# Parameter columns and constants in one transfer, and two 0/1 matrices made by VectorE

## The chip, the cores and the metric

The kernel runs on the 8 cores of one Trainium2 chip. Each core has TensorE (PE), VectorE (DVE), ScalarE (ACT), GpSimd (POOL) and SyncE (SP, which only issues transfers), and 16 DMA engines. All cores run the same program on their own 64 of the 512 positions, and none waits for another. The time is that of the slowest core in device microseconds; three runs of the kernel before gave 263.46, 263.52 and 260.94, median 263.46 us.

## What is computed

One decoder layer over 512 positions, width 1024, in float32. Cut to what matters here:

```
mod = silu(c) @ w_ada + b_ada                      # six vectors: shift, scale, gate, twice
h = rmsnorm(x, g_mix) * (1 + sc_m) + sh_m
proj = h @ w_in                                    # queries, keys, values of two head groups
k_cmp = rmsnorm(compress(kc, ...), k_norm_cmp)     # 8 + 8 heads; the second group has three branches
x = x + gt_m * (concat(o_a, o_b) @ w_out)
h = rmsnorm(x, g_ffn) * (1 + sc_f) + sh_f
x = x + gt_f * ((silu(gate) * up) @ w_down)        # gate, up = split(h @ w_gu), hidden width 2816
```

## The kernel before

The program is written out by hand, one instruction list per engine; the lists meet only in semaphores. Each core computes keys and values for all 512 positions and queries, attention output and FFN for its own 64.

**The order of the work.** TensorE's list is: bias by distance (L1060), the sum of squares of x (L1067), the first product of the adaLN weights (`rows`, L1048), the reciprocal norms spread over the partitions (L1074), the first adaLN vector turned into columns (`columns`, L1055), and then three projection phases of eight steps each (L1114 and L1093), attention (from L1323), output projection (L1316), FFN up (L1395) and FFN down (L1418).

**Weights.** Nearly all of them pass once through rings of 1 MB slots (`main`, `ring_a`, `ringe`, `ringz`, `ringm`, ...), and through `wraw` in pairs for the key and value weights. SP issues them in one fixed order and waits, where a slot is to be used again, for the engine that frees it (`main_used` by TensorE, `w_lo` by VectorE, `ffn_used`). GpSimd issues the later adaLN weights.

**The start of SP's list** (L340 to L376): `xs` in four transfers of 512 KB with `par` behind the first; then the first slot of `main`, the constants `shp`, the first pair of `wraw`, more of `main`. SP's next free slot of `main` after the first four is given by TensorE's first `rows`.

**Small data.** Two SBUF tensors hold what is neither weight nor activation:

- `par`, 128 x 87 words, from `cols`: the vector c, biases, gains, position columns, masks per block. Readers: ScalarE's Silu (L505), VectorE's `bg` and `gv` (L742, L745), later `am` and `sh` (L764, L766) and others.
- `shp`, 128 x 417 words, from `shc`: the identity (128 columns), `blk1` (1 where two indices lie in the same half of 64), `pairm` (1 where two indices agree modulo 64), a mask of 32 columns, and the column `sel`. TensorE waits for it once, at L1071, ahead of the first use of the identity (L1074). `blk1` is used once at L1306 (third projection phase), `pairm` once at L1365 (behind the output projection); the mask at L976.

**ScalarE's start** (L502 to L515): it issues the two small tables `relS` and `onehS`, waits for `par`, does Silu, one Sqrt of a constant that brings the other function table in, and then eight squares of `xs`, two for each transfer; from the fifth on each also waits for VectorE's addition four back. **VectorE's start** (L741 to L754): it waits for `par`, makes `bg` and `gv`, and adds up the squares.

Of the kernel before, what the change touches and what calls it, by code (L numbers as in the profile page):

```python
# [26 lines left out]
P = 128  # L27
# [37 lines left out]
C_BLK = C_FAR + 8  # L65
N_COLS = C_BLK + 8
G_QA, G_KA, G_QB, G_KSL, G_KWN, G_KCMP = range(6)
S_ID, S_BLK, S_PAIR, S_MASK = 0, 128, 256, 384
S_SEL = S_MASK + NC
S_W = S_SEL + 1  # L70
V_GTM, V_SCF, V_SHF, V_GTF = range(4)


# [2 lines left out]
    return bass.AP(ap.tensor, ap.offset + off, [list(ap.ap[0])] + dims)  # L76


def layer(nc, xT, cols, shc, oneh, rel, off, gain, ada_e, ada_p, wkv1, wkv2, wq, w1, wo, gu0, gu1, dn, dl,
          wgl, w2, out):  # L80


# [2 lines left out]
    with ExitStack() as top:  # L85
# [6 lines left out]
        ps = [top.enter_context(nc.psum_tensor(f"ps{i}", [P, 512], F32)) for i in range(8)]  # L92


        par = sb("par", [P, N_COLS])
        shp = sb("shp", [P, S_W])
        ident, blk1 = shp[:, S_ID:S_ID + P], shp[:, S_BLK:S_BLK + P]
        pairm = shp[:, S_PAIR:S_PAIR + P]
        ones = sb("ones", [P, TOK])
        eps = sb("eps", [P, 1])  # L100
        silc = sb("silc", [P, KD])
# [69 lines left out]
        with ExitStack() as c:  # L171
# [28 lines left out]
        mrow = mixT[:, 0:4, :].rearrange("p k t -> p (k t)")  # L200

        grow = mixT[:, :, :].rearrange("p k t -> p (k t)")
        sel = shp[:, S_SEL:S_SEL + 1]
        tb = lambda k: buf4[:, k % 4, :]


# [5 lines left out]
        late_slot = lambda h: ada_slot(h // 2)[:, D * (h % 2):D * (h % 2) + D]  # L212
        late_sem = lambda h: (s_al[h // 2], 16) if h < 8 else (s_ap[h // 2 % 4], 16 * (h // 8))

        s_par, s_shc, s_rel, s_gl, s_w2, s_off, s_gff, s_bvd = map(
            sem, "par_in shc_in rel_in gl_in w2_in offs_in gff_in bias_dram".split())
        s_x = [sem(f"x{i}_in") for i in range(4)]
        s_al = [sem(f"ada_l{i}_in") for i in range(4)]
        s_ap = [sem(f"ada_p{i}_in") for i in range(4)]
# [118 lines left out]
        @block.sync  # L338
        def _(sp):
            for i in range(4):  # L340
                sp.dma_start(xs[:, 2 * i:2 * i + 2, :], xT[i]).then_inc(s_x[i], 16)
                if i == 0:
                    sp.dma_start(par[:, :], cols).then_inc(s_par, 16)

            def keyval(p):
                if p == KD // 2:

                    sp.wait_ge(s_bvp, 1)
                elif p >= 2:
                    sp.wait_ge(s_wlo, pair_free(p))  # L350
                sp.dma_start(pair_slot(p), wkv1[p] if p < KD // 2 else wkv2[p - KD // 2]).then_inc(raw_sem(2 * p)[0], 16)

            def mainw(j):
                if j >= 4:
                    sp.wait_ge(s_used, j - 3)
                src = ada_e[j] if j < I_Q else wq[j - I_Q] if j < I_C else w1[j - I_C] if j < I_O else wo[j - I_O]
                sp.dma_start(main[:, main_slot(j), :], src).then_inc(s_m[main_slot(j)], 16)

            def next_offset(v):

                sp.wait_ge(s_lc, KD * (v - 1) + 1)
                offset(v)

            def offset(v):
                sp.dma_start(offs[0:1, :], off[v:v + 1, :]).then_inc(s_off, 16)

            mainw(0)
            sp.dma_start(shp[:, :], shc).then_inc(s_shc, 16)
            keyval(0)
            mainw(1)  # L370
            sp.wait_ge(s_init, 1)
            offset(0)
            for kk in range(2, KD):
                mainw(kk)
                if kk % 2 == 0:
                    keyval(kk // 2)  # L376
            keyval(KD // 2)
            for j in range(4):
                mainw(I_Q + j)
                if j == 0:  # L380
                    next_offset(1)
                else:
                    keyval(KD // 2 + j)
            for j in range(4):
                mainw(I_C + j)
                if j == 2:
                    next_offset(2)
                if j % 2 == 0:
                    keyval(KD + j // 2)
            keyval(KD + 2)  # L390
            keyval(KD + 3)
            for j in range(4):
                mainw(I_O + j)
                if j == 2:
                    next_offset(3)

            def ffn(f):
                kind, i = order_f[f % NS]
                if f >= NS:
                    sp.wait_ge(s_fu, f - NS + 1)  # L400
                elif kind == "w":
                    sp.wait_ge(s_used, I_O + 1 + i)
                elif kind in "ae":

                    sp.wait_ge(s_lc, 26 + 2 * i + 4 * (kind == "e"))
                elif kind == "z":

                    sp.wait_ge(s_pw, N_KV if i % 2 else 2 * KD + 4)
                elif kind == "c" and i == 0:
                    sp.wait_ge(s_kc, 1)  # L410
                elif kind == "m":

                    sp.wait_ge(*((s_pvA, 1), (s_S, 4), (s_L, 4))[i])
                elif kind == "n":

                    sp.wait_ge(*((s_pvB, 1), (s_L, 12), (s_S, 12))[i])
                if f < N_F - 1:
                    sp.dma_start(f_slot(f), f_src(f)).then_inc(f_sem(f)[0], 16)
                else:
                    for i, s_ in enumerate((f_sem(f)[0], s_last)):  # L420
                        sp.dma_start(f_slot(f)[:, D * i:D * i + D], dl[i]).then_inc(s_, 16)

            for f in range(N_F):
                ffn(f)
            result(sp, 0)
            sp.wait_ge(s_out, 64)
# [311 lines left out]
        def _(dve):  # L738
            STT = nc.vector.scalar_tensor_tensor
            TT = nc.vector.tensor_tensor  # L740
            dve.wait_ge(s_par, 16)  # L741
            nc.vector.tensor_scalar(bg[:, :], par[:, C_BSC:C_BSC + KD], 1.0, None, ALU.add).then_inc(s_pre, 1)  # L742
            g_ = lambda i: par[:, C_GAIN + i:C_GAIN + i + 1]
            for v, (q, k) in enumerate(((G_QA, G_KA), (G_QB, G_KSL), (G_QB, G_KWN), (G_QB, G_KCMP))):
# [224 lines left out]
            for t in range(12):  # L969
                normalise(t)  # L970
                if t + 2 < 12:
                    logits(t + 2)
                if t == 1:
                    dve.wait_ge(s_sc, 1)
                    link(TT(cm[:, :, :], MISC[:, 0:P].rearrange("p (r n) -> p r n", n=NC),
                            view(shp[:, S_MASK:S_MASK + NC], [[0, 4], [1, NC]]), ALU.add))  # L976
                    link(nc.vector.tensor_reduce(small[:, 32:36], cm[:, :, :], AXX, ALU.max))
                    TT(cm[:, :, :], cm[:, :, :], view(small[:, 32:33], [[1, 4], [0, NC]]), ALU.subtract
                       ).then_inc(s_cm, 1)
                if t == 3:  # L980
                    dve.wait_ge(s_cx, 1)
                    link(nc.vector.tensor_reduce(small[:, 36:40], cm[:, :, :], AXX, ALU.add))
                    link(nc.vector.reciprocal(small[:, 40:44], small[:, 36:40]))

                    link(STT(small[:, 44:48], gate[:, 0:4], par[:, C_VALID:C_VALID + 1], small[:, 40:44],
                             ALU.mult, ALU.mult))
                    TT(cm[:, :, :], cm[:, :, :], view(small[:, 44:45], [[1, 4], [0, NC]]), ALU.mult
                       ).then_inc(s_pc, 1)
                if t == 5:
                    dve.wait_ge(s_pcT, 1)  # L990
                    for r in range(4):
                        i = nc.vector.tensor_copy(pcbd[32 * r:32 * r + 32, r, :], MISC[32 * r:32 * r + 32, P:2 * P])
                    i.then_inc(s_pce, 1)
                if t in (0, 2):
                    late(22 + t // 2)
                if t == 4:
                    mod_late(V_SHF, ADA)
# [40 lines left out]
        def _(pe):  # L1038
# [29 lines left out]
            mm.then_inc(s_ssp, 1)  # L1068
            pe.wait_ge(s_silc, 1)
            rows(0)  # L1070
            pe.wait_ge(s_shc, 16)  # L1071
            pe.wait_ge(s_xrec, 1)
            for i in range(4):
                mm = MM(ps[3][:, P * i:P * i + P], view(xst[:, 1, i:i + 1], [[0, P]]), ident, start=True, stop=True)  # L1074
# [208 lines left out]
            for kk in range(KD):  # L1283
# [13 lines left out]
                elif kk == 4:  # L1297
                    pe.wait_ge(s_gelu, 1)
                    for ht in range(2):
                        mm = nc.tensor.transpose(MISC[:, P * ht:P * ht + P], hidn[:, P * ht:P * ht + P], ident)  # L1300
                    mm.then_inc(s_hT, 1)
                elif kk == 5:
                    compressed()
                elif kk == 6:
                    pe.wait_ge(s_kce, 2)
                    MM(MISC[:, 416:416 + NC], blk1, kcw[:, 2, :], start=True, stop=True).then_inc(s_kcs, 1)  # L1306

            def project(half):
# [130 lines left out]
                down(N_HID - 1, b, D * b + HALF).then_inc(s_y, 1)  # L1439


def shape_constants(core):
    shc = np.zeros((P, S_W), np.float32)
    i = np.arange(P)
    shc[:, S_ID:S_ID + P] = np.eye(P)
    shc[:, S_BLK:S_BLK + P] = i[:, None] // 64 == i // 64
    shc[:, S_PAIR:S_PAIR + P] = i[:, None] % 64 == i % 64
    first = (TOK * (core + 1) + CS * np.arange(NC)) % SEQ
    q = TOK * core + i % 64
    hidden = (first + CL - 1 > q[:, None]) | (first + CL > SEQ)  # L1450
    shc[:, S_MASK:S_MASK + NC] = np.where(hidden, NEG, 0.0)
    shc[::32, S_SEL] = 1.0
    return shc, (~hidden.all(axis=1)).astype(np.float32)


def buckets_by_distance():
# [101 lines left out]
```

## Time and profile before

| | us |
|---|---|
| median of three runs | 263.46 |
| lowest, highest | 260.94, 263.52 |
| the profiled execution | 260.9 |
| its span on core 2, the slowest | 258.8 |
| spans of the other cores | 256.7 to 258.7 |

| engine of core 2 | busy us | share | instructions |
|---|---|---|---|
| PE | 224.5 | 87% | 1380 |
| DVE | 124.8 | 48% | 224 |
| ACT | 90.5 | 35% | 181 |
| POOL | 25.8 | 10% | 42 |

All times of the profile are microseconds from the first instruction of the core. Busy time is the union of an engine's instructions; DMA share is the mean busy share of the 16 DMA engines (packets of two queues that overlap can bring it over 1 in a short stretch), and GB/s what they moved. A transfer is shown by the issue on its queue (SPq, ACTq, POOLq), with KB and the time from issue to landing. In brackets or behind "<-" stands what ended an idle time. Here DMA is nearly always busy and TensorE mostly: which of them sets the end is not to be read from shares, but from the waits in the tail.

### The profile page before, as it was taken

What the parts mean: (1) busy time and instruction counts of PE and PEld (TensorE: products, weight loads), DVE (VectorE), ACT (ScalarE), POOL (GpSimd) and SP (SyncE); (2) the same over time, 40 slices, a digit from 0 to 9 for tenths busy, and PEclk for the clock granted to TensorE, in tenths of its full rate; (3) what the DMA queues carried; (4) which work ended last, traced back from release to release, by engine and by line L of the source; (5) the groups of instructions that cost most, each with busy time, mean ns of one, the idle gap of its engine ahead of it and who ended that gap; (6) DMA issues with size and microseconds to landing.
All of it is one profiled execution on the core that took longest, in us unless ns stands there. A gap on an engine that the chain in (4) does not pass through costs nothing.

```text
span 258.8 us, 3509 instructions; the slowest of 8 cores (256.7 to 258.8 us)
## 1 busy us (share of the span) xinstructions
PE 224.5 (87%) x1380; PEld 133.9 (52%) x1380; DVE 124.8 (48%) x224; ACT 90.5 (35%) x181; POOL 25.8 (10%) x42
## 2 busy tenths in 40 slices
PE   3287939999989999989999877799999999997674
PEld 0066617777855468846578454244333334584342
DVE  0636626776736675757456598740596101010002
ACT  5614122223583218695531864644130000000000
POOL 3013000000320460520000000000000000000000
PEclk9999989999999999999999999889999999999999
DMA  7999999999999989999999999999999999999981
GB/s 167 321 319 318 356 315 359 340 326 336 349 307 320 346 303 335 329 337 322 328 318 343 323 343 339 346 341 349 338 341 351 339 334 333 356 313 337 333 318 53
DMA packets 13716, 83.35 MB, mean 322 GB/s; under 512 B 1933, under 2 KB 2606, under 8 KB 4996
## 3 DMA queue, kind: packets, MB, share of 16 engines
q1 hardware_dynamic: 10536, 65.42, 75.1%
q0 software_dynamic: 2624, 17.30, 20.3%
q10 hardware_dynamic: 540, 0.40, 0.6%
q8 instruction: 11, 0.18, 0.3%
q14 instruction: 5, 0.04, 0.0%
HBM read 82.79 MB, written 0.33 MB: 321 GB/s over the span
## 4 chain that ended last, share of the span: by engine, by line
PE 61%; DMA 24%; DVE 5%; ACT 3%; issue 3%; SPq 2%; DVEq 0%
PE ps L1093 23%; DMA main<-dn_dram 13%; DMA main<-ada_e_dram 11%; PE ps L1395 11%; PE ps L1114 3%; PE ps L1104 3%; PE ps L1263 3%; PE ps L1316 3%; PE ps L1169 2%; PE ps L1048 2%; PE ps L1180 2%; PE ps L1201 2%; PE ps L1212 1%; PE ps L1418 1%; DVE L L948 1%
## 5 line engine op out<-in xcount | busy, mean ns | idle before, releaser
L1093 PE MATMUL ps<-whi,hhi 128*128 128x512 f32 x96 | 40.3, 420 | 1.2 <-ACT VB L643 1.2
L1093 PE MATMUL ps<-whi,hlo 128*128 128x512 f32 x96 | 37.9, 394 | 0.0
L1093 PE MATMUL ps<-wlo,hhi 128*128 128x512 f32 x96 | 37.7, 393 | 0.0
L525 ACT ACTIVATE whi<-wraw 128x512 fp32r<-128x512 f32 (+1 forms) x20 | 14.1, 711 | 36.2 <-PE ps L1093 27.4
L1093 PEld LDWEIGHTS ps<-whi,hhi 128*128 128x128 f32 x96 | 18.3, 190 | 12.3 <-issue 6.5
L784 DVE TENSOR_TENSOR wlo<-wraw,whi 128x512 fp32r<-128x512 f32 (+1 forms) x20 | 16.4, 820 | 16.4 <-ACT whi L525 16.4
L1093 PEld LDWEIGHTS ps<-whi,hlo 128*128 128x128 f32 x96 | 18.2, 189 | 4.2
L1093 PEld LDWEIGHTS ps<-wlo,hhi 128*128 128x128 f32 x96 | 18.3, 190 | 3.2
L802 DVE SCALAR_TENSOR_TENSOR acc_l<-ring_a,silc,acc_l 128x1024 f32<-128x1024 f32 x12 | 17.4, 1450 | 0.5
L1026 DVE TENSOR_TENSOR actn<-ps,sil 128x512 f32<-128x512 f32 (+1 forms) x3 | 1.9, 646 | 29.3 <-ACT sil L730 29.3
L802 DVE SCALAR_TENSOR_TENSOR acc_l<-ringe,silc,acc_l 128x1024 f32<-128x1024 f32 x12 | 15.4, 1281 | 0.7 <-DMA ringe<-ada_p_dram 0.2
L1048 PE MATMUL ps<-main,silc 128*32 128x256 f32 x128 | 10.3, 447 | 5.4 <-DMA main<-ada_e_dram 5.4
L1033 DVE TENSOR_TENSOR h<-ps,mod 128x256 f32<-128x256 f32 x2 | 0.8, 422 | 24.4 <-PE ps L1418 24.4
L1180 PE MATMUL ps<-shp,L 128*128 128x128 f32 x48 | 8.1, 298 | 4.5 <-DVE L L962 2.5
L686 ACT ACTIVATE PT<-ps 128x512 f32<-128x512 f32 x12 | 7.1, 597 | 13.3 <-PE ps L1180 13.2
L730 ACT ACTIVATE sil<-ps 128x512 f32<-128x512 f32 (+1 forms) x3 | 1.7, 562 | 27.4 <-PE ps L1395 27.4
L1180 PEld LDWEIGHTS ps<-shp,L 128*128 128x128 f32 x48 | 5.3, 147 | 11.4 <-DVE L L964 4.5
L1395 PE MATMUL ps<-ringz,xof 128*64 128x512 f32 (+3 forms) x56 | 11.1, 534 | 0.1
L536 ACT ACTIVATE hhi<-buf,sh 128x512 fp32r<-128x512 f32 x8 | 5.8, 722 | 8.8 <-DVE buf L774 8.8
L1104 PE MATMUL ps<-main,ho 128*64 128x512 f32 x32 | 7.7, 604 | 1.3 <-ACT VA L552 1.3
L1048 PEld LDWEIGHTS ps<-main,silc 128*32 128x32 f32 x128 | 3.7, 121 | 9.7 <-DMA main<-ada_e_dram 6.3
L679 ACT ACTIVATE L<-L,nmx 128x512 f32<-128x512 f32 x12 | 8.6, 713 | 0.0
(207 smaller groups left out, 377.4 us busy)
## 6 DMA issues: line engine op xcount, KB each, us to landing
main<-ada_e_dram SPq DMA_DIRECT2D x8, 1024.0 KB, 20.2
ring_a<-ada_p_dram POOLq DMA_DIRECT2D x8, 1024.0 KB, 12.1
ringe<-ada_p_dram POOLq DMA_DIRECT2D x6, 1024.0 KB, 12.1
ringz<-gu_dram SPq DMA_DIRECT2D x6, 1024.0 KB, 20.8
main<-wq_dram SPq DMA_DIRECT2D x4, 1024.0 KB, 18.7
main<-w_dram SPq DMA_DIRECT2D x4, 1024.0 KB, 10.6
main<-wo_dram SPq DMA_DIRECT2D x4, 1024.0 KB, 10.7
main<-gu_dram SPq DMA_DIRECT2D x4, 1024.0 KB, 16.9
```

What stands on the lines that cost most here:

```text
L525: nc.scalar.activation(split(0, w), raw_slot(w), ACT.Copy).then_inc(s_whi, 1)
L679: nc.scalar.activation(l_, l_, ACT.Exp, bias=nmx[:, t:t + 1], scale=-1.0, accum_out=sums[:, t:t + 1]).then_inc(s_E, 1)
L784: TT(split(1, w), raw_slot(w), split(0, w).bitcast(F32), ALU.subtract).then_inc(s_wlo, 1)
L802: ins = STT(acc_l[:, :], w_, s_, acc_l[:, :], ALU.mult, ALU.add)
L1048: mm = MM(MISC[q:q + 32, 256:512], view(silc[:, k:k + 1], [[0, 32]]), main[:, main_slot(e), 256 * k:256 * k + 256], start=(k < 4), stop=(k ...
L1093: mm = MM(bank[:, :], H[h][:, kk, P * t:P * t + P], split(p, w)[:, c0:c0 + 512], start=(kk == 0 and i == 0), stop=(kk == KD - 1 and i == 2))
L1104: mm = MM(Q_BANK[64 * a:64 * a + 64, :], ho[:, kk, :], main[:, main_slot(I_Q + j), c:c + HALF], start=(kk == 0), stop=(kk == KD - 1))
L1114: mm = MM(ps[b][:, :], split(w, kk)[:, P * b:P * b + P], H[h][:, kk, :], start=(kk == 0 and i == 0), stop=(kk == KD - 1 and i == 2))
L1180: mm = nc.tensor.transpose(T_BANK[t % 2][:, P * j:P * j + P], L[:, t % 4, P * j:P * j + P], ident)
L1263: mm = MM(MISC[64 * kv:64 * kv + 64, 0:256], R[:, kv, c, :, :].rearrange("p g n -> p (g n)"), main[:, main_slot(I_C + j), 512 * c4 + 256 * ...
L1316: mm = MM(O_BANK[64 * a:64 * a + 64, :], mixT[:, kk, :], main[:, main_slot(j), c:c + HALF], start=(kk == 0), stop=(kk == KD - 1))
L1395: mm = MM(ps[1 + 2 * (s % 2) + b][64 * a:64 * a + 64, at - lo:at - lo + n], h2T[:, kk, :], f_slot(f)[:, c:c + n], start=(kk == 0), stop=(k ...
```

## The change

`cols` becomes 128 x 256 words (1 KB rows) and holds, behind its 87 columns, the identity, the mask and `sel`. It is still SP's second transfer. The transfer of `shc` behind the first slot of `main` is gone, and the tensor `shp` too. `blk1` and `pairm` lie in a new tensor `grp` that VectorE fills: four clears of 64 x 64 for `blk1` ahead of its wait for `par`, and two additions of 128 x 64, identity's left half plus its right half, for the two halves of `pairm`. The semaphore `groups_set` takes the place of `shc_in`; TensorE waits for `par` at the old place and for `groups_set` ahead of the use of `blk1`. All other tensors keep their place in SBUF.

```diff
@@ -65,9 +65,10 @@
 G_QA, G_KA, G_QB, G_KSL, G_KWN, G_KCMP = range(6)
-S_ID, S_BLK, S_PAIR, S_MASK = 0, 128, 256, 384
+S_ID = N_COLS
+S_MASK = S_ID + P
 S_SEL = S_MASK + NC
-S_W = S_SEL + 1
+PAR_W = 256
 V_GTM, V_SCF, V_SHF, V_GTF = range(4)
@@ -76,7 +77,7 @@
 
-def layer(nc, xT, cols, shc, oneh, rel, off, gain, ada_e, ada_p, wkv1, wkv2, wq, w1, wo, gu0, gu1, dn, dl,
+def layer(nc, xT, cols, oneh, rel, off, gain, ada_e, ada_p, wkv1, wkv2, wq, w1, wo, gu0, gu1, dn, dl,
           wgl, w2, out):
@@ -92,10 +93,9 @@
 
-        par = sb("par", [P, N_COLS])
-        shp = sb("shp", [P, S_W])
-        ident, blk1 = shp[:, S_ID:S_ID + P], shp[:, S_BLK:S_BLK + P]
-        pairm = shp[:, S_PAIR:S_PAIR + P]
+        par = sb("par", [P, PAR_W])
+        grp = sb("grp", [P, 2 * P])
+        ident, blk1, pairm = par[:, S_ID:S_ID + P], grp[:, 0:P], grp[:, P:2 * P]
         ones = sb("ones", [P, TOK])
@@ -200,7 +200,7 @@
         grow = mixT[:, :, :].rearrange("p k t -> p (k t)")
-        sel = shp[:, S_SEL:S_SEL + 1]
+        sel = par[:, S_SEL:S_SEL + 1]
         tb = lambda k: buf4[:, k % 4, :]
@@ -212,8 +212,8 @@
 
-        s_par, s_shc, s_rel, s_gl, s_w2, s_off, s_gff, s_bvd = map(
-            sem, "par_in shc_in rel_in gl_in w2_in offs_in gff_in bias_dram".split())
+        s_par, s_grp, s_rel, s_gl, s_w2, s_off, s_gff, s_bvd = map(
+            sem, "par_in groups_set rel_in gl_in w2_in offs_in gff_in bias_dram".split())
         s_x = [sem(f"x{i}_in") for i in range(4)]
@@ -365,7 +365,6 @@
             mainw(0)
-            sp.dma_start(shp[:, :], shc).then_inc(s_shc, 16)
             keyval(0)
@@ -738,7 +737,13 @@
             TT = nc.vector.tensor_tensor
+            for a in range(2):
+                for b in range(2):
+                    nc.vector.memset(blk1[64 * a:64 * a + 64, 64 * b:64 * b + 64], 1.0 if a == b else 0.0)
             dve.wait_ge(s_par, 16)
+            for b in range(2):
+                i = TT(pairm[:, 64 * b:64 * b + 64], ident[:, 0:64], ident[:, 64:P], ALU.add)
+            i.then_inc(s_grp, 1)
             nc.vector.tensor_scalar(bg[:, :], par[:, C_BSC:C_BSC + KD], 1.0, None, ALU.add).then_inc(s_pre, 1)
@@ -973,7 +978,7 @@
                     link(TT(cm[:, :, :], MISC[:, 0:P].rearrange("p (r n) -> p r n", n=NC),
-                            view(shp[:, S_MASK:S_MASK + NC], [[0, 4], [1, NC]]), ALU.add))
+                            view(par[:, S_MASK:S_MASK + NC], [[0, 4], [1, NC]]), ALU.add))
                     link(nc.vector.tensor_reduce(small[:, 32:36], cm[:, :, :], AXX, ALU.max))
@@ -1068,7 +1073,7 @@
             rows(0)
-            pe.wait_ge(s_shc, 16)
+            pe.wait_ge(s_par, 16)
             pe.wait_ge(s_xrec, 1)
@@ -1303,6 +1308,7 @@
                     pe.wait_ge(s_kce, 2)
+                    pe.wait_ge(s_grp, 1)
                     MM(MISC[:, 416:416 + NC], blk1, kcw[:, 2, :], start=True, stop=True).then_inc(s_kcs, 1)
@@ -1439,18 +1445,15 @@
 
-def shape_constants(core):
-    shc = np.zeros((P, S_W), np.float32)
+def shape_constants(core, par):
     i = np.arange(P)
-    shc[:, S_ID:S_ID + P] = np.eye(P)
-    shc[:, S_BLK:S_BLK + P] = i[:, None] // 64 == i // 64
-    shc[:, S_PAIR:S_PAIR + P] = i[:, None] % 64 == i % 64
+    par[:, S_ID:S_ID + P] = np.eye(P)
     first = (TOK * (core + 1) + CS * np.arange(NC)) % SEQ
     q = TOK * core + i % 64
     hidden = (first + CL - 1 > q[:, None]) | (first + CL > SEQ)
-    shc[:, S_MASK:S_MASK + NC] = np.where(hidden, NEG, 0.0)
-    shc[::32, S_SEL] = 1.0
-    return shc, (~hidden.all(axis=1)).astype(np.float32)
+    par[:, S_MASK:S_MASK + NC] = np.where(hidden, NEG, 0.0)
+    par[::32, S_SEL] = 1.0
+    return (~hidden.all(axis=1)).astype(np.float32)
 
@@ -1516,7 +1519,7 @@
     b = a["b_ada"][0].reshape(6, D)
-    cols = np.zeros((P, N_COLS), np.float32)
+    cols = np.zeros((P, PAR_W), np.float32)
     cols[:, C_C:C_C + KD] = col(a["c"][0])
@@ -1538,15 +1541,14 @@
     for core in range(NCORES):
-        shc, valid = shape_constants(core)
         mine = cols.copy()
-        mine[:, C_VALID] = valid
+        mine[:, C_VALID] = shape_constants(core, mine)
 
         blocks = (core + 8 - np.arange(8)) % 8
         mine[:, C_BLK:C_BLK + 8] = np.where(blocks > core, NEG, 0.0)
         maps.append({f"{k}_dram": v for k, v in dict(
             xT=np.ascontiguousarray(np.roll(xrows, -TOK * (core + 1), 2).reshape(P, 4, 2, SEQ).transpose(1, 0, 2, 3)),
-            cols=mine, shc=shc, **shared).items()})
+            cols=mine, **shared).items()})
 
     nc = _bacc.Bacc("TRN2", target_bir_lowering=False, num_devices=1, dynamic_dma_scratch_size=2048)
     args = [nc.dram_tensor(n, v.shape, mybir.dt.from_np(v.dtype), kind="ExternalInput").ap()

```

What stands on the queues and engines: the start of SP's list before, with the transfers' destination, source and shape:

```order
1 L341 DMA xs<-xT_dram 128x1024
2 L343 DMA par<-cols_dram 128x87
3 L341 DMA xs<-xT_dram 128x1024 x3
4 L357 DMA main<-ada_e_dram 128x2048
5 L368 DMA shp<-shc_dram 128x417
6 L351 DMA wraw<-wkv_dram 128x1536
7 L357 DMA main<-ada_e_dram 128x2048
```

and of the change:

```order
1 L341 DMA xs<-xT_dram 128x1024
2 L343 DMA par<-cols_dram 128x256
3 L341 DMA xs<-xT_dram 128x1024 x3
4 L357 DMA main<-ada_e_dram 128x2048
5 L351 DMA wraw<-wkv_dram 128x1536
6 L357 DMA main<-ada_e_dram 128x2048
```

The second transfer is wider, the one of `shp` is gone, and all behind it stand one place earlier.

VectorE's start before, up to the additions of squares (`rsb`):

```order
1 L742 TENSOR_SCALAR bg<-par 128x8 [waits par_in]
2 L745 SCALAR_TENSOR_TENSOR gv<-par 128x1 x4
3 L751 TENSOR_TENSOR rsb<-buf 128x512 [waits xsq]
4 L754 TENSOR_TENSOR rsb<-rsb,buf 128x512 [waits xsq_added,xsq] x6
5 L841 RECIPROCAL xst<-xst 128x4 [waits xstd,pre_done,silc_done]
```

and of the change:

```order
1 L742 MEMSET grp 64x64 x4
2 L745 TENSOR_TENSOR grp<-par 128x64 [waits par_in]
3 L745 TENSOR_TENSOR grp<-par 128x64
4 L747 TENSOR_SCALAR bg<-par 128x8
5 L750 SCALAR_TENSOR_TENSOR gv<-par 128x1 x4
6 L756 TENSOR_TENSOR rsb<-buf 128x512 [waits xsq]
```

Four clears stand ahead of the wait for `par`, and two additions between that wait and `bg`. TensorE's list has the same instructions in the same order; where it read `shp` it reads `par` or `grp`.

## Rows read from the trace of the kernel before

**Rows 1.** The page's head: span and transfers of core 2.
```profile
span 258.8 us, 3509 instructions; the slowest of 8 cores (256.7 to 258.8 us)
...
DMA packets 13716, 83.35 MB, mean 322 GB/s; under 512 B 1933, under 2 KB 2606, under 8 KB 4996
```
**Rows 2.** Windows, core 2: stretch, busy PE, PEld, DVE, ACT, POOL; PEclk, DMA share, GB/s.
```profile
0.00:3.00 3.00, 0.00 (x0) 0.00 (x0) 0.00 (x0) 1.23 (x1) 2.21 (x9) 1.00 0.41 122
3.00:6.00 3.00, 1.63 (x4) 0.47 (x5) 0.44 (x5) 1.59 (x4) 0.00 (x0) 1.00 1.00 195
6.00:12.00 6.00, 1.94 (x5) 0.38 (x3) 3.46 (x5) 4.44 (x9) 0.00 (x0) 1.00 1.03 319
12.00:17.00 5.00, 3.26 (x24) 2.37 (x24) 1.56 (x4) 0.46 (x2) 0.00 (x0) 1.00 0.99 298
17.00:251.00 234.00, 214.02 (x1322) 128.49 (x1316) 117.70 (x207) 82.83 (x168) 23.61 (x33) 0.99 0.99 335
```
**Rows 3.** The same windows of core 0 (first three rows) and of core 7.
```profile
3.00:6.00 3.00, 0.00 (x0) 0.00 (x0) 0.06 (x1) 0.10 (x2) 0.00 (x0) 1.00 1.03 245
6.00:12.00 6.00, 3.57 (x8) 0.84 (x8) 3.16 (x10) 5.87 (x11) 0.00 (x0) 1.00 0.98 300
...
17.00:251.00 234.00, 217.58 (x1346) 130.45 (x1340) 119.97 (x207) 82.93 (x168) 23.70 (x33) 0.99 0.99 337
...
3.00:6.00 3.00, 1.32 (x4) 0.42 (x5) 0.44 (x5) 1.52 (x4) 0.00 (x0) 1.00 1.05 197
6.00:12.00 6.00, 2.25 (x6) 0.42 (x4) 2.82 (x5) 3.81 (x8) 0.00 (x0) 1.00 0.97 303
...
17.00:251.00 234.00, 213.85 (x1328) 127.77 (x1320) 119.56 (x207) 83.03 (x168) 23.82 (x33) 1.00 0.99 336
```
**Rows 4.** Waits, core 2, 230 to 256 us: total, times, longest.
```profile
PE ps L1418 <- DMA ringn<-dn_dram: 2.9, 2, 1.7
PE ps L1418 <- DMA ringm<-dn_dram: 2.5, 3, 1.4
...
PE ps L1418 <- DMA main<-dn_dram: 0.7, 1, 0.7
```
**Rows 5.** Chain that ended last, core 2, from 210 us: start, us, what.
```profile
217.94 33.62 DMA main<-dn_dram
```
**Rows 6.** DMA issues, core 2: queue, count, KB each, us to landing.
```profile
main<-w_dram SPq DMA_DIRECT2D x4, 1024.0 KB, 10.6
...
shp<-shc_dram SPq DMA_DIRECT2D x1, 208.5 KB, 12.0
```
**Rows 7.** Timeline, SP, core 2: start, us, line, transfer.
```profile
3.59 1.10 SPq L368 DMA_DIRECT2D shp<-shc_dram  x1
...
7.65 10.18 SPq L357 DMA_DIRECT2D main<-ada_e_dram  x2
```
**Rows 8.** DMA in 12 to 16 us: core 2 (two rows), then core 6.
```profile
DMA packets 294, 1.13 MB, mean 282 GB/s; under 512 B 32, under 2 KB 160, under 8 KB 250
...
q1 hardware_dynamic: 294, 1.13, 97.5%
...
DMA packets 322, 1.34 MB, mean 334 GB/s; under 512 B 33, under 2 KB 161, under 8 KB 256
```
**Rows 9.** DMA, core 2, 3.6 to 4.0 us (three rows; q1 SP, q10 ACT), 4.0 to 4.6.
```profile
DMA packets 148, 0.11 MB, mean 268 GB/s; under 512 B 107, under 2 KB 136, under 8 KB 148
...
q1 hardware_dynamic: 108, 0.08, 225.8%
q10 hardware_dynamic: 40, 0.03, 22.4%
...
DMA packets 4, 0.02 MB, mean 27 GB/s; under 512 B 0, under 2 KB 0, under 8 KB 4
```
**Rows 10.** Timeline, GpSimd, core 2: start, us, line, operation.
```profile
0.75 0.15 POOL L430 MEMSET ones<- 128x64 f32 x1 [0.29 <-POOLq L1551]
```
**Rows 11.** Timeline, VectorE, core 2; idle time and its releaser in brackets.
```profile
4.43 0.17 DVE L742 TENSOR_SCALAR bg<-par 128x8 f32<-128x8 f32 x1 [4.43 <-DMA par<-cols_dram]
...
7.30 0.69 DVE L751 TENSOR_TENSOR rsb<-buf 128x512 f32<-128x512 f32 x1 [2.43 <-ACT buf L515]
```
**Rows 12.** ScalarE: timeline of core 6; by lines, core 2, 0 to 20 us.
```profile
7.02 0.21 ACT L505 ACTIVATE silc<-par 128x8 f32<-128x8 f32 x1 [3.96 <-DMA par<-cols_dram]
...
L515 ACT ACTIVATE buf<-xs 128x512 f32<-128x512 f32 x8 | 4.6, 619 | 1.6 <-DMA xs<-xT_dram 1.6
```

## The prediction

> **What bounds the kernel now.** I first read the head of the page: core 2 ends last with a span of 258.8 us, the others lie between 256.7 and that [rows 1]. The run with this profile took 260.9 us, so 2.1 us lie around the span. The three times of before are 263.46, 263.52 and 260.94; the profiled run agrees with the lowest. I work out a difference against 260.9 and put it on the median, 263.46.
>
> Then come the transfers. The kernel moves 83.35 MB [rows 1]. Cut into stages, the DMA engines of core 2 are busy 0.99 of the time from 17 to 251 us, at 335 GB/s; before that they are slower, 122 GB/s up to 3 us, 195 up to 6, 319 up to 12 and 298 up to 17 us [rows 2]. Cores 0 and 7 have 337 and 336 GB/s in the long stretch [rows 3], as the other five. TensorE is busy 214 of the 234 us there [rows 2], so either could set the end. The tail decides: behind 230 us TensorE waits six times for down-projection weights, 2.9 + 2.5 + 0.7 = 6.1 us in all [rows 4]. The chain ends in the same way, with 33.62 us of a transfer issued at 217.94 [rows 5] that was simply queued. **The kernel ends when its stream of bytes ends, plus about 7 us** (251.6 to 258.8), and TensorE could come up to 6.1 us later without moving it. A microsecond less of stream, anywhere, is a microsecond less at the end, as long as the queue never runs dry. It doesn't: even the loads of the compression weights, the quickest of 1 MB, take 10.6 us from issue to landing [rows 6], against 3.1 us that 1.05 MB needs at 335 GB/s, so 7.5 us of queue stand ahead of them.
>
> **The change, part by part.**
>
> *Bytes.* Before, `par` is 128 x 87 words and `shp` 128 x 417: 44.5 + 213.5 = 258.0 KB. After, one transfer of 128 x 256 words, 131.1 KB. So 127.0 KB less; at 335 GB/s that is 0.38 us. This is the floor of the gain, if rows of any length cost only their bytes.
>
> *What `shp` costs in the stream.* It is issued at 3.59 and lands 12.0 us later, at 15.6 us [rows 6, 7]. Its 128 rows of 1668 B are found in the stretch 12 to 16 us: of 294 packets there 128 lie between 512 B and 2 KB (160 less 32). The rate is 282 GB/s in core 2 and 334 in core 6 [rows 8], the ends of the eight cores, whose mean is 316. Against 335 that is 19 x 4 = 76 KB not moved, 0.23 us. With its bytes (213.5 KB, 0.64 us) the transfer costs **0.87 us** as I take it; 0.64 us at least, and with core 2's own 282 GB/s 0.64 + 0.63 = 1.27 us.
>
> *What `par` costs.* In 3 to 6 us core 2 moved 195 GB/s where 6 to 12 us had 319 [rows 2]: 124 x 3 = 372 KB, 1.17 us lost. Core 0 has 245 and 300, core 7 197 and 303 [rows 3]; the means over the eight are 215 and 306, so 273 KB or 0.9 us. Inside it, 3.6 to 4.0 us of core 2 holds 107 packets under 512 B, nearly all of them the 348 B rows of `par`; the SP queue's 108 packets there took 2.258 x 16 x 0.4 us / 108 = 134 ns each, while the ACT queue's 40 (mostly the 1 KB rows of the one-hot table) took 36 ns each. But packets overlap there (a share over 2), the rate was 268 GB/s, and the real hole comes behind: 4.0 to 4.6 us with 4 packets and 27 GB/s [rows 9]. So rows of 1 KB give back between nothing and 0.9 us; the trace doesn't say which, and I take the middle, **0.45 us**. The 87 KB that `par` grows by cost 0.28 us at 306 GB/s.
>
> The Trainium skill ("DMA: Bandwidth & Descriptors", Specifications) asks for at least 512 B per transfer for full rate and says that below it the engine does a read-modify-write. By that alone the new rows are rid of the whole 0.9 us, and the sum below would be 1.5 instead of 1.04; the 134 ns against 36 ns agree in direction, the 268 GB/s in the same 0.4 us don't.
>
> *Sum:* 0.87 + 0.45 - 0.28 = **1.04 us** less stream. Bounds: 0.38 (bytes alone) and 1.27 + 0.9 - 0.28 = 1.9 us.
>
> *SP's issues.* `shp` took 1.10 us of SP, and everything behind it is issued that much earlier. I cost that at nothing: it only lengthens the queue. By 7.65 us, where SP stops for a free slot [rows 7], it has issued 2048 KB of `xs`, four slots of `main`, two of `wraw`, 208.5, 43.5 and 4 KB, 8.1 MB; by 17 us 0.37 + 0.59 + 1.91 + 1.49 = 4.36 MB are moved [rows 2]. The other 3.8 MB last 11 us, to about 28 us, and the next slot is freed at about 17.8 us (7.65 + 10.18, two issues and the wait between them [rows 7]). The order listing shows that no other transfer changes place.
>
> *VectorE.* Four clears of 64 x 64 go ahead of its first wait. GpSimd's clear of 64 columns took 0.15 us [rows 10]; four are 0.6 us, at most 1 us, in the 4.43 us that VectorE waits for `par` anyway. Then two sums of 128 x 64 stand between the landing of `par` and `bg`. The nearest rows are `bg` itself, 0.17 us for 8 columns, and 0.69 us for 512 columns [rows 11]; by columns that is 0.23 each, 0.46 us together, between 0.34 and 1.38 us. They lie in the 2.43 us in which VectorE waits for ScalarE's squares [rows 11], and ScalarE waits for nothing of VectorE's until its fifth square. If the sums took over 1.2 us each the cover would be gone, and each microsecond more would delay the sum of squares; TensorE's 6.1 us at the tail come behind that.
>
> *The waits.* TensorE's wait for `shp`, over at 15.6 us, becomes one for `par`, which lands in the first microseconds; the identity's first use stands behind the sum of all eight squares and the first row products, and no wait of TensorE's for `shp` is in the profile, so neither is felt. The new wait for the two group matrices stands in the third projection phase, over a hundred microseconds behind the sums.
>
> *Where `par` starts the compute.* In core 6 ScalarE waits for `par` until 7.02 us; in core 2 VectorE gets it at 4.43, and the squares then wait 1.6 us for `xs` [rows 11, 12]. Cores 0, 3 and 5 are like core 6. There 0.28 us more bytes or faster rows move the compute by tenths, which the 6.1 us at the tail take up.
>
> **The rivals.** A change under 1% (2.6 us) is about what a measurement of this kernel can't tell from none; its own three times differ by that.
> - *A, forecast (0.62):* 263.46 - 1.04 = 262.4 us; with the bounds 261.6 to 263.1.
> - *B, nothing arrives (0.19):* the stream is limited by what all cores draw together, not by its own packets, and the slow start is start-up that stays. Then the 0.38 us of bytes come, less what hides in the slow start: 263.3 us. For it speaks that all cores have the same 335 to 337 GB/s [rows 2, 3]; against it the dip at 12 to 16 us just where the 1668 B rows are.
> - *C, a fixed price for each transfer (0.15):* the 0.6 us hole stands while SP issues `shp` for 1.10 us [rows 7, 9]. If both transfers bring such a hole, core 2 gets its whole 1.17 us back, and 0.87 + 0.6 for `shp`, less 0.28: 2.36 us, 261.1 us. Against it: at the rows of `shp` the share stays at 0.975 [rows 8]. The Trainium skill ("DMA: Bandwidth & Descriptors", Anatomy of one DMA — SWDGE (gpsimd) path) fits each DMA of that path with 2.0 us plus its bytes over 436 GB/s; for `shp` that would be an estimate of 2.5 us, and nothing here shows it for SP's queue.
> - *D, slower (0.04):* the larger `par` lands late, the first products wait, no slot is freed and the queue runs dry. It decides where the first release passes 28 us instead of 17.8, so where `par` lands 10 us later, at 15 us instead of 4.4 in core 2. From there each microsecond costs one; 4 us beyond give 263.46 + 4 - 1.04 = 266.4 us. But only 0.5 MB of `xs` stands ahead of `par` in the queue.
>
> **The numbers.** A is my prediction, 262.4 us. The range goes down to the lower level that the runs of before show (260.94 less 1.04 is 259.9) and up past B: 259.9 to 263.9. Faster by over 1% (below 260.8): half of C and some of A with a low draw, 0.12. Slower by over 1%: D, 0.04. Within 1%: 0.84.
>
> **What would show it.** Right: 0.13 MB less in all; some 128 packets fewer under 512 B; a rate in 3 to 6 us above 215 GB/s over the cores, and in 12 to 16 us near 335; VectorE still idle ahead of its first addition; waits of several microseconds at the tail; a span shorter by about as much as the stream. Wrong: a hole at 4.0 to 4.6 us that stays (then the 0.45 falls), a dip at 12 to 16 us that stays, or tail waits that vanish, which would mean that TensorE and not the stream sets the end.

## The result and the profile after

| | before | after |
|---|---|---|
| median of 20 runs, us | 261.96 | 260.75 |
| lowest to highest | 260.9 to 285.2 | 259.78 to 263.76 |
| profiled execution; its span, core | 260.9; 258.8, core 2 | 260.75; 258.7, core 3 |
| transfers, MB; packets under 512 B | 83.35; 1933 | 83.23; 1789 |

(The 285.2 us is a disturbed execution; ratios and mean spans leave such ones out.) The ratio is 0.9956, with a 95% interval of 0.9936 to 0.9977: 0.6 to 1.7 us less, 1.15 in the middle. Two later comparisons of the same pair, on other occasions, gave 0.9985 (0.9951 to 1.0019) and 0.9961 (0.9936 to 0.9986). Weighted by their intervals the three make 0.9963, give or take 0.0014, so **0.97 us less, between 0.6 and 1.3**. The forecast was 1.04. Of the 1.65 us between 262.4 and 260.75 most is the starting point: the three runs that stood ahead of the prediction had a median of 263.46, twenty have 261.96.

The time is that of the slowest of eight cores and scatters by chance. The **mean span**, over the eight cores and all executions of a run, scatters less, and for the later runs the spans of both kernels are known. The change shortens it by 0.86 us, give or take 0.32, in the second comparison and by 0.66, give or take 0.26, in the third; together **0.74 us, give or take 0.20**.

The head of the page after, and the windows of its slowest core (columns as in [rows 2]):

```profile
span 258.7 us, 3515 instructions; the slowest of 8 cores (257.1 to 258.7 us)
...
DMA packets 13573, 83.23 MB, mean 322 GB/s; under 512 B 1789, under 2 KB 2462, under 8 KB 4852
```

```profile
0.00:3.00 3.00, 0.00 (x0) 0.00 (x0) 0.37 (x4) 1.28 (x1) 2.20 (x9) 1.00 0.41 147
3.00:6.00 3.00, 0.71 (x2) 0.21 (x3) 0.57 (x7) 0.56 (x3) 0.00 (x0) 1.00 0.95 201
6.00:12.00 6.00, 2.86 (x7) 0.62 (x5) 3.43 (x8) 5.13 (x10) 0.00 (x0) 1.00 1.00 307
12.00:17.00 5.00, 3.09 (x24) 2.39 (x24) 1.73 (x4) 0.65 (x2) 0.00 (x0) 1.00 1.01 325
17.00:251.00 234.00, 212.98 (x1324) 126.61 (x1316) 119.37 (x207) 82.94 (x168) 24.54 (x33) 0.99 0.99 335
```

Against [rows 2] the stretch 12 to 17 us rose from 298 to 325 GB/s, the long one stayed at 335, and **3 to 6 us is as slow as it was**: 201 GB/s here, and over the eight cores a mean of 220 after against 215 before. The rows of `shp` are gone from 12 to 16 us, where no packet between 512 B and 2 KB is left ([rows 8] had 128):

```profile
DMA packets 204, 1.23 MB, mean 307 GB/s; under 512 B 25, under 2 KB 25, under 8 KB 142
```

VectorE's start after, and SP's (timeline, core 3; idle time and its releaser in brackets):

```profile
0.82 0.42 DVE L742 MEMSET grp<- 64x64 f32 x4 [0.82 <-PEq L1553]
5.43 0.36 DVE L745 TENSOR_TENSOR grp<-par 128x64 f32<-128x64 f32 x2 [4.18 <-DMA par<-cols_dram]
...
8.30 0.69 DVE L756 TENSOR_TENSOR rsb<-buf 128x512 f32<-128x512 f32 x1 [2.16 <-ACT buf L514]
```

```profile
3.09 0.49 SPq L357 DMA_DIRECT2D main<-ada_e_dram  x1
3.62 0.99 SPq L351 DMA_DIRECT2D wraw<-wkv_dram  x1
4.65 0.78 SPq L357 DMA_DIRECT2D main<-ada_e_dram  x1
```

The four clears took 0.42 us and the two additions 0.36 us, all covered: 2.16 us of idle time are left ahead of the first addition of squares, where [rows 11] had 2.43. The issue at 3.6 us takes 0.99 us although it is no longer that of `shp` (1.10 us in [rows 7]): a long issue belongs to that moment, not to that transfer. The waits of TensorE in the tail (230 to 256 us) are 8.8 us here against 6.1 in [rows 4]:

```profile
PE ps L1424 <- DMA ringn<-dn_dram: 3.1, 2, 1.7
PE ps L1424 <- DMA ringz<-dn_dram: 2.7, 2, 1.7
PE ps L1424 <- DMA ringm<-dn_dram: 2.5, 3, 1.2
...
PE ps L1424 <- DMA main<-dn_dram: 0.5, 1, 0.5
```

Half of the 0.97 us is visible by 30 us already. Over the eight cores the kernel before has moved 8.762 MB by then (mean), the changed one 8.814 MB. So it is 52 KB further with 127 KB less to move: 179 KB, 0.53 us at 335 GB/s. That is one execution of each: the changed kernel itself had moved 8.83 MB by then in one of the later runs and 8.60 in the other, so this reading is weak by itself.

### The profile page after: what moved, and what is told of

Its sections match the earlier page's. It is cut to its first block, busy times and chain, and to the rows that moved or that the text cites. A ratio compares the mean times of both kernels' runs of the same rounds, so it can differ in the third digit from the quotient of the medians.

```text
span 258.7 us, 3515 instructions; the slowest of 8 cores (257.1 to 258.7 us)
## 1 busy us (share of the span) xinstructions
PE 223.3 (86%) x1380; PEld 132.0 (51%) x1380; DVE 127.1 (49%) x230; ACT 90.6 (35%) x181; POOL 26.7 (10%) x42
## 2 busy tenths in 40 slices
DMA packets 13573, 83.23 MB, mean 322 GB/s; under 512 B 1789, under 2 KB 2462, under 8 KB 4852
## 4 chain that ended last, share of the span: by engine, by line
PE 58%; DMA 24%; DVE 8%; ACT 5%; issue 3%; SPq 0%; ACTq 0%; DVEq 0%
PE ps L1098 20%; DMA main<-dn_dram 13%; PE ps L1401 12%; DMA main<-ada_e_dram 10%; PE ps L1109 3%; PE ps L1268 3%; PE ps L1322 3%; PE ps L1174 2%; PE ps L1053 2%; PE ps L1119 2%; DVE rsb L759 2%; DMA par<-cols_dram 2%; PE ps L1185 2%; PE ps L1206 1%; PE ps L1217 1%
## 5 line engine op out<-in xcount | busy, mean ns | idle before, releaser
L789 DVE TENSOR_TENSOR wlo<-wraw,whi 128x512 fp32r<-128x512 f32 (+1 forms) x20 | 17.0, 852 | 13.1 <-ACT whi L524 13.1
L1053 PE MATMUL ps<-main,silc 128*32 128x256 f32 x128 | 9.4, 416 | 3.2 <-DMA main<-ada_e_dram 3.1
L1185 PE MATMUL ps<-par,L 128*128 128x128 f32 x48 | 7.9, 290 | 4.5 <-DVE L L967 2.5
L1185 PEld LDWEIGHTS ps<-par,L 128*128 128x128 f32 x48 | 5.1, 141 | 11.4 <-DVE L L969 4.9
L732 ACT ACTIVATE actT<-ps 128x512 f32<-128x512 f32 (+1 forms) x3 | 1.7, 562 | 19.0 <-PE ps L1386 19.0
## 6 DMA issues: line engine op xcount, KB each, us to landing
main<-wo_dram SPq DMA_DIRECT2D x4, 1024.0 KB, 13.3
main<-gu_dram SPq DMA_DIRECT2D x4, 1024.0 KB, 19.3
```

The source lines that it names most:

```text
L789: TT(split(1, w), raw_slot(w), split(0, w).bitcast(F32), ALU.subtract).then_inc(s_wlo, 1)
L1053: mm = MM(MISC[q:q + 32, 256:512], view(silc[:, k:k + 1], [[0, 32]]), main[:, main_slot(e), 256 * k:256 * k + 256], start=(k < 4), stop=(k ...
L1185: mm = nc.tensor.transpose(T_BANK[t % 2][:, P * j:P * j + P], L[:, t % 4, P * j:P * j + P], ident)
```

## The experiments

A part of a microsecond is hard to time in this kernel, so the first four runs take the disputed costs many times over. The ratios are all against the kernel before; where I give a difference to the changed kernel, the changed kernel stands at 0.9963 of before (first four runs), or at its ratio in the same set of runs.

### What bytes and rows cost: four runs with transfers added

Each adds transfers of zeros behind the first slot of `main`, into ring space that is used from some 90 us on. The edit, for eight of the old `shp`'s size:

```diff
             mainw(0)
+            for i in range(8):
+                sp.dma_start(pad_at[:, 417 * i:417 * i + 417], pad[i]).then_inc(s_pad, 16)
             keyval(0)
...
+            pool.wait_ge(s_pad, 128)
             pair(6)
```

The others have one of 3336 words a row, sixteen of 87 words, and sixteen of 256 words.

> The changed kernel plus one transfer of 128 rows of 3336 words (13.3 KB rows, 1.708 MB), issued by SP behind the first slot of `main`, into the ring space that is first used much later. This is the yardstick for bytes alone. If the kernel ends when its stream of bytes ends, 1.708 MB at 335 GB/s add 5.1 us to the changed kernel, so 4.0 us over the kernel before. If TensorE's chain sets the end and has slack in the stream, less: nothing to 2 us over the changed kernel.

> The changed kernel plus eight transfers of the size of the removed one (128 rows of 1668 B), at the removed one's place; together the bytes of x_one. If a row of 1668 B costs only its bytes: 5.1 us over the changed kernel, as x_one. With the 0.87 us of the prediction for each: 7.0 us, so 5.8 us over the kernel before. With a hole of 0.6 us for each transfer (rival C): 11.8 us, 10.6 over before.

> The changed kernel plus sixteen transfers of the old size of `par` (128 rows of 348 B, 0.713 MB together). By bytes alone 2.1 us over the changed kernel. By the prediction's middle (0.13 us of bytes and 0.45 us more for each) 9.3 us. By the whole 134 ns for each row, 17 us. A hole per transfer as in rival C would give at least 12 us.

> The changed kernel plus sixteen transfers of the new size of `par` (128 rows of 1 KB, 2.10 MB together). By bytes alone, which is what the prediction takes for rows of 1 KB, 6.3 us over the changed kernel, 5.1 over before. With a hole of 0.6 us per transfer 16 us. If 1 KB rows are short rows too, something between.

| run | added | bytes at 335 GB/s | ratio to before (95%) | over the changed kernel | the same by mean span |
|---|---|---|---|---|---|
| x_one | 1 x 13.3 KB rows | 5.1 us | 1.0183 (1.0125 to 1.0241) | 5.7 us | 5.2 us |
| x_1668x8 | 8 x 1668 B rows | 5.1 us | 1.0241 (1.0195 to 1.0286) | 7.3 us | 6.6 us |
| x_348x16 | 16 x 348 B rows | 2.1 us | 1.0178 (1.0109 to 1.0247) | 5.6 us | 4.5 us |
| x_1024x16 | 16 x 1 KB rows | 6.3 us | 1.0317 (1.0262 to 1.0372) | 9.2 us | 8.9 us |

(The fifth column is (ratio / 0.9963 - 1) x 260.3 us, where 260.3 is 0.9963 of the 261.28 us of the kernel before in this set; give or take 1.5 us. The last is the mean span over 257.2 us, which is the 257.9 of the kernel before in this set less 0.74; give or take 0.3 to 0.5.) Three things follow. First, bytes that TensorE never waits for by name cost their full time: 5.7 us, by the mean span 5.2, for 5.1 us of bytes, so **the stream counts**. Second, there is no hole per transfer: rival C asked for 11.8 us for the eight and 16 us for the sixteen of 1 KB. Third, added transfers cost something over their bytes, but little. By the times, with x_one's overhead taken off in proportion to bytes, it is (7.3 - 5.7) / 8 = 0.2 us for each 128 rows of 1668 B, (5.6 - 2.4) / 16 = 0.2 for 348 B and (9.2 - 7.0) / 16 = 0.14 for 1 KB, each give or take 0.1 to 0.2. By the mean spans it is 0.2 us each for 1668 B and 0.15 us each for both 348 B and 1 KB: at the end of the kernel the row's length makes no difference that can be seen.

The traces show part of it. Here is the DMA summary of the first 30 us of core 2, in the order of the table:

```profile
DMA packets 1685, 8.79 MB, mean 293 GB/s; under 512 B 212, under 2 KB 428, under 8 KB 1072
```

```profile
DMA packets 2642, 8.58 MB, mean 286 GB/s; under 512 B 317, under 2 KB 1538, under 8 KB 2181
```

```profile
DMA packets 3804, 7.58 MB, mean 253 GB/s; under 512 B 2489, under 2 KB 2703, under 8 KB 3344
```

```profile
DMA packets 3748, 8.72 MB, mean 291 GB/s; under 512 B 462, under 2 KB 2671, under 8 KB 3314
```

The eight cores' means are 8.876, 8.654, 7.811 and 8.634 MB. Against the first, the eight of 1668 B cost 222 KB, or 28 KB each, **0.08 us** at 335 GB/s; the sixteen of 348 B 67 KB each, **0.20 us**; the sixteen of 1 KB 15 KB each, **0.05 us**. Spread over 16 engines that is 25 ns for a 348 B row over its bytes, and 6 ns for a 1 KB row.

These are not prices of rows alone, and the 0.20 us least of all. SP needs 0.73 us to issue one of the sixteen, which brings 44.5 KB, or 61 GB/s; the weights behind them are issued at 15.5 us instead of 4.6 in x_one. In core 2 of x_348x16, SP's issues and the summaries of 15 to 16 and of 17 to 18 us:

```profile
3.75 11.69 SPq L371 DMA_DIRECT2D ringe<-pad_dram  x16
```

```profile
DMA packets 944, 0.29 MB, mean 293 GB/s; under 512 B 944, under 2 KB 944, under 8 KB 944
```

```profile
DMA packets 100, 0.08 MB, mean 83 GB/s; under 512 B 91, under 2 KB 91, under 8 KB 100
```

Where the queue is full of them, short rows alone run at 293 GB/s (246 in the mean of the cores, some of which have idle engines by then), so 44.5 KB of them cost 0.15 to 0.18 us against 0.13 at the full rate: **0.02 to 0.05 us over their bytes**. Behind them the queue is nearly dry: from 16 to 20 us the eight cores move 0.8 MB in the mean where a full stream has 1.3, and that is half of what the run lacks at 30 us. The sixteen of 1 KB moved 1.07 MB from 15 to 18 us, as much as a full stream; what they cost more by the end falls later in part, at 30 to 46 us (5.07 MB against 5.41 in x_one). The 134 ns a row of [rows 9] were time in flight, with packets side by side, not time lost.

### The change in parts

The whole again, only the matrices, only the joining, and `par` behind `xs`. In the second the transfer of constants stays, 161 words wide, and VectorE's two additions stand behind `w_low(KD)`; in the third `PAR_W = 504` and nothing is made by VectorE. The fourth is one line:

```diff
-                if i == 0:
+                if i == 3:
                     sp.dma_start(par[:, :], cols).then_inc(s_par, 16)
```

> The changed kernel once more, beside its parts on the same chip. From the prediction 1.04 us under the kernel before (ratio 0.996). With the prices that the extra transfers showed in the traces up to 30 us (0.20 us over its bytes for 128 rows of 348 B, 0.08 for 1668 B, 0.05 for 1 KB) the change is worth 0.38 + 0.15 + 0.08 = 0.6 us (ratio 0.9977).

> Only the matrices: `par` stays 128 x 87 words, `shp` stays a transfer at its place but is cut to identity, mask and `sel` (128 x 161 words, rows of 644 B), and VectorE makes the two matrices (its additions stand behind the first phase, where `shp` has landed). 131 KB less, as many rows and transfers as before. Bytes alone: 0.39 us under before. The prediction's row prices: the same 0.39 us and the shorter rows as dear as the long ones. If transfers and rows were all that counts and not bytes: 0.

> Only the joining: one transfer of 128 x 504 words (rows of 2016 B) at the place of `par`, the matrices in it, nothing made by VectorE. The bytes of before, one transfer fewer, no row under 512 B. By the prediction's terms 0.23 + 0.45 us under before, and `par` lands about 0.7 us later. By the prices of the extra transfers 0.2 us under before. If only bytes count: 0.

> The changed kernel with `par` behind all four transfers of `xs` instead of behind the first. If the hole at 4 to 5 us comes from the rows of `par` (the prediction), the rate in 3 to 6 us rises from 220 GB/s to about 300 and the hole shows up later, with `par`. If it is start-up, 3 to 6 us stays at 0.65 to 0.70 MB. `par` lands near 9 to 10 us instead of 4.5 to 7, so the squares and all compute start up to 4 us later; if the stream sets the end, the time is that of the changed kernel within 0.5 us, if TensorE's chain sets it, up to 4 us more.

| run | ratio to before (95%) | us against before | mean span against before |
|---|---|---|---|
| c_after | 0.9985 (0.9951 to 1.0019) | -0.4 | -0.86 (0.32 either way) |
| p_split | 0.9970 (0.9940 to 0.9999) | -0.8 | -0.70 (0.22) |
| p_merged | 0.9984 (0.9955 to 1.0012) | -0.4 | -0.45 (0.23) |
| h_par_last | 1.0110 (1.0056 to 1.0164) | +2.9 | +1.17 (0.45) |

By their times the first three can't be told from each other. The mean spans say a little more: each part alone gives something. p_merged moves the bytes of before and still gains 0.45 us, so bytes are not all; whether that is the transfer less or the rows of `par`, and whether it is the 0.2 us of the prices above or the 0.68 of the prediction, its interval doesn't settle.

The fourth surprised me: 3.3 us slower than the changed kernel beside it (2.0 by the mean span). It does answer its first question: 3 to 6 us holds 0.725 MB over the cores against 0.749 in the changed kernel of the same set, so the slow start is not the rows of `par`. But `par` lands 6 us later (12.5 us instead of 6.3 in the mean), and the compute with it, and that was not covered. In core 2, ScalarE's first row and the windows from 17 us:

```profile
12.73 0.21 ACT L504 ACTIVATE silc<-par 128x8 f32<-128x8 f32 x1 [9.68 <-DMA par<-cols_dram]
```

```profile
17.00:30.00 13.00, 8.31 (x54) 5.79 (x56) 7.70 (x15) 4.50 (x10) 2.74 (x5) 1.00 0.99 341
30.00:46.00 16.00, 16.00 (x105) 12.05 (x106) 10.11 (x20) 4.72 (x9) 0.54 (x1) 1.00 0.94 272
46.00:230.00 184.00, 174.80 (x1032) 101.52 (x1032) 102.32 (x179) 74.56 (x154) 20.10 (x27) 0.99 0.99 331
```

Between 30 and 46 us the stream carries 272 GB/s here; over the eight cores it moves 4.65 MB in the mean, where the changed kernel of the same set has 5.29 MB, 331 GB/s. So the queue did run short. It is 0.6 MB behind at 46 us and 1.0 MB from 100 us to the end, which is 3.0 us of stream: the time lost is stream lost.

### What sets the end: compute delayed, bytes removed, `par` on another queue

The delay, behind `gv` on VectorE, moves no transfer:

```diff
             i.then_inc(s_gvd, 1)
+            for n in range(14):
+                nc.vector.memset(mod0[:, :], 0.0).then_inc(s_slow, 1)
+                dve.wait_ge(s_slow, n + 1)
```

The removal, in SP's list of FFN loads (`D` is half a slot):

```diff
-                    sp.dma_start(f_slot(f), f_src(f)).then_inc(f_sem(f)[0], 16)
+                    w_ = D if NS + 4 <= f < NS + 4 + 2 else SLOT_W
+                    sp.dma_start(f_slot(f)[:, 0:w_], f_src(f)[:, 0:w_]).then_inc(f_sem(f)[0], 16)
```

And in h_par_act `act.dma_start(par[:, :], cols)` is ScalarE's first instruction instead of SP's second.

> The changed kernel with fourteen clears of `mod0` (128 x 512, each waited for) behind `gv` on VectorE, so that the additions of squares and all compute start some 3 to 5 us later while every transfer stays at its place. By the prediction (TensorE may come 6.1 us later) the time is that of the changed kernel within 0.5 us. From the run with `par` behind `xs` (landing 6.7 us later, 3.3 us lost, the stream below full rate at 34 to 46 us) some 3.4 us are covered and each microsecond more costs one: a delay of 5 us costs 1.6 us. If the landing of `par` itself was what cost there, nothing here.

> The changed kernel with two of the down-projection loads (the fifth and sixth slot that are filled a second time) cut to half their columns, so half of two weight blocks is stale and the output differs: 1.05 MB less late in the stream, no instruction of an engine less. If the stream sets the end and TensorE has its 6 us of waits in the tail: 3.1 us under the changed kernel, 4 us under before. If TensorE sets the end: 0.

> The changed kernel with `par` issued as ScalarE's first transfer instead of SP's second, so that it lands 1 to 3 us earlier and the two small tables 0.6 us later. If the start of the compute is covered by some 3 us of queue, as the last run says, an earlier start gives nothing: within 0.3 us of the changed kernel. If the start is on the path in the cores where `par` lands at 7 us, up to 2 us less.

> The changed kernel once more on the chip of these runs. Two measurements so far: ratio 0.9956 and 0.9985. With 0.6 us from the prices of rows and bytes 0.9977; with the prediction's 1.04 us 0.996.

| run | ratio to before (95%) | us against c_after2 | mean span against c_after2 |
|---|---|---|---|
| d_dve | 1.0178 (1.0135 to 1.0222) | +5.7 | +4.3 |
| l_less2 | 0.9900 (0.9869 to 0.9931) | -1.6 | -2.4 |
| h_par_act | 0.9989 (0.9958 to 1.0020) | +0.7 | -0.1 |
| c_after2 | 0.9961 (0.9936 to 0.9986) | | |

(The mean spans are good to 0.3 us, the times to about 1.)

**d_dve.** The clears took 0.48 us each and 0.17 us of waiting, more than I had reckoned; VectorE's first addition of squares starts at 15.6 us instead of 8.9 (means over the cores), 6.8 us later. 5.7 us of it reach the end (4.3 by the mean span). Core 7, SP's timeline and the windows:

```profile
6.44 0.48 SPq L352 DMA_DIRECT2D wraw<-wkv_dram  x1
6.97 19.34 SPq L358 DMA_DIRECT2D main<-ada_e_dram  x2
36.33 0.33 SPq L352 DMA_DIRECT2D wraw<-wkv_dram  x1
```

```profile
30.00:46.00 16.00, 16.00 (x112) 11.45 (x105) 9.98 (x18) 5.62 (x10) 0.54 (x1) 1.00 0.79 257
46.00:230.00 184.00, 174.82 (x1026) 101.73 (x1027) 103.46 (x182) 74.69 (x154) 20.50 (x27) 0.99 0.98 334
```

and its DMA engines from 30 to 46 us in 40 slices of 0.4 us, busy tenths:

```profile
DMA  9999888999984441000004967999999989969989
```

The same core of the changed kernel:

```profile
6.33 0.61 SPq L351 DMA_DIRECT2D wraw<-wkv_dram  x1
6.98 12.37 SPq L357 DMA_DIRECT2D main<-ada_e_dram  x2
29.21 0.33 SPq L351 DMA_DIRECT2D wraw<-wkv_dram  x1
```

```profile
30.00:46.00 16.00, 16.00 (x104) 11.75 (x97) 11.40 (x20) 4.68 (x8) 1.08 (x2) 1.00 1.01 343
```

```profile
DMA  9989999889999979989998998899979999999989
```

The engines fall to four tenths from 34.8 us and are idle for some 2 us from 36.4 us: everything issued until then had landed, and SP issued nothing more before 36.33. What it waited for is not the slot of `main` but the next one in its list, the third pair of `wraw`, which VectorE's first `w_low` steps set free. In the changed kernel that issue is at 29.21 us. So between 29 us and the queue's end at about 35 us lie some 6 us, less the 2 us that the new transfer needs until bytes move again: some 4 us of cover at this place. It is not the only place. Over the eight cores the stream is 0.7 MB behind c_after2 at 46 us, 1.0 MB at 60 us and 1.6 MB at 140 us, and stays so until 230 us: 4.8 us of stream, lost in several later dips too. And TensorE's waits in the tail still are 6.7 us in this core, and 6.6 us in the mean of the eight against 7.5 in c_after2: **a delay of 6.8 us took 0.9 us of them, because the stream gets later too**.

**l_less2.** The mean span of the profiled executions is 254.9 us against 257.8 in c_after2, but that is one execution of each; over all of them it is 2.4 us, give or take 0.3, and the times give 1.6, give or take 1.0, of the 3.1 us that the bytes are worth. So bytes late in the stream count, but not in full: some three quarters of them reach the end. TensorE's waits in the tail fell from 7.5 to 5.9 us in the mean. The chain of core 3 ends as before, with the queued load, earlier:

```profile
216.22 33.02 DMA main<-dn_dram
```

**h_par_act** did not do what it was made for: `par` landed at 5.2 to 7.3 us, the changed kernel's own 4.6 to 7.1 again, although it was issued first. So it says nothing about an earlier start. A first place on ScalarE's queue did not bring the landing forward.

## Why the prediction came out as it did

- **The stream's bytes set the end: right in the main.** Adding 5.1 us of bytes early cost 5.7 (5.2 by the mean span); taking 3.1 away late gave 1.6 (2.4). So "a microsecond less of stream, anywhere, is a microsecond less at the end" holds for the early stretch, where the change lies, and not in full for the last.
- **The bytes, 0.38 us: right**, with 83.35 MB against 83.23. The growth of `par` (0.28) is part of them.
- **`shp` at 0.87 us: about right.** 0.64 of bytes and 0.08 (traces) to 0.2 (times, mean spans) for its rows and the transfer itself, 0.7 to 0.8. The dip at 12 to 16 us mostly went: 316 GB/s became 329 in the mean.
- **`par`'s rows give back 0.45 us: wrong, the term that was mis-sized.** The runs with sixteen transfers put it between nothing and 0.15 us: no difference by the mean spans, 0.02 to 0.05 where the queue is full, and 0.20 - 0.05 = 0.15 by the bytes at 30 us, of which SP's slow issuing is a part. The step took the slow start for the rows' doing; the start is equally slow with 1 KB rows (220 against 215 GB/s) and with `par` elsewhere. The Trainium skill ("DMA: Bandwidth & Descriptors", Specifications) asks for at least 512 B per transfer for full rate. The trace agrees in direction, with 293 GB/s at best where only 348 B rows run, but that is 0.02 us for the 128 of them.
- **The sum.** With the measured prices it is 0.38 + (0 to 0.15) + (0.08 to 0.2), so 0.5 to 0.7 us instead of 1.04. The times of the three comparisons give 0.6 to 1.3, the mean spans of two of them 0.5 to 0.9. The forecast is nearer the middle of the times, but by a term that the added transfers don't bear out: that is luck, in a change of the size of the noise.
- **VectorE's new work costs nothing: right**, 0.36 us for the additions where 0.46 was taken, with 2.16 us of cover left.
- **"TensorE could come up to 6.1 us later without moving it": wrong.** A delay of 6.8 us cost 5.7, one of 6 us 3.3 (4.3 and 2.0 by the mean span). The tail's waits are hardly slack: SP issues a load when TensorE or VectorE frees a slot, so a late compute chain makes a late stream, 1.6 and 1.0 MB behind, and most of the waits at its end remain.
- **"It only lengthens the queue", dry at 28 us against a release at 17.8: wrong.** The step looked at one release only. The next place in SP's list waits until 29.2 us, beyond the 28 us that I had worked out; what the sum left out, one adaLN load of GpSimd's (issued at 19.3 us in core 7) and the fifth slot of `main`, together 2.1 MB or 6.3 us of stream, carries the queue to 35 us. The change itself was not hurt, as it didn't move the start by more than tenths.
- **The rivals.** B was right that the slow start is start-up that stays, which is what took the 0.45 away. Its sum is excluded: it had 0.16 us, the times start at 0.6 and the mean spans at 0.5, over the 0.38 of the bytes alone. Whether the 335 GB/s are each core's own limit or a shared one, no run tests. C is refuted by the added transfers. D did not happen, but its mechanism is real (the queue runs dry in d_dve) and its turning point was set far too late: 10 us, where 6 already cost 3.3.

## What to carry to other kernels

Where the DMA engines are full from the first microseconds to the last, a transfer of 128 rows cost here its bytes at the stream's rate plus at most two tenths of a microsecond; a price much above that should be tried in bulk before it is believed. A trial in bulk has its own trap: many small transfers can take the issuing queue longer than the stream needs to move them, and then the queue runs dry. Waits for data at the end of such a kernel are hardly slack for the compute: follow the issuing queue's list to each place where it waits for a slot, and compare each with the time at which all that was issued so far has landed.

## What was not expected of the hardware

All eight cores start slowly with any layout tried: 0.28 to 0.30 MB in the first 3 us and 0.65 to 0.69 in the next 3 in the runs before, after and x_one, where 3 us of full stream carry 1.0 MB. The rows of `par` are 348 B in the first and 1 KB in the other two. A transfer issued first on ScalarE's queue landed no earlier than one issued second on SP's, at 5.2 to 7.3 us. And packet durations overlap so much in this phase (a share of 2.258 in [rows 9]) that 134 ns a packet meant a few nanoseconds lost: 944 such rows passed in 1 us on 16 engines, 17 ns each.
